# Hybrid attention block: x read transposed, products from its first block of channels, 1/rms applied on evacuation, memory keys and values beside the GLA heads

### Which function is being tuned?

```
h = rmsnorm(x, norm_pre_w)                       # x * w / rms(x)
dq, dk, dv, gq, gk, gv, g_lr, mq, gate = split(h @ w_in)
a     = dilated_attention(dq / 8, dk, dv, rel_bias)        # 12 heads of 64
decay = log_sigmoid(g_lr @ w_gate2 + b_gate) / 16
o_gla = gla_attention(gq * 128**-0.5, gk, gv, decay, gla_norm_w)   # 4 heads, keys 128, values 256
kv    = rmsnorm(mem, mem_norm_w) @ w_mem_kv               # 256 memory tokens
o_mem = memory_attention(mq / 8, kv)                       # 4 heads of 64
y     = (concat(a, o_gla, o_mem) * silu(gate)) @ w_out
out   = x + rmsnorm(y, norm_post_w)
```

### Which lines change?

x also comes transposed from the host (x_t, sixteen blocks of 128 channels by 1,024 tokens, each core its own), and so does the memory (units mt). For each block of channels the kernel loads x_t, multiplies by the norm's weight, splits it, and multiplies it at once with a unit of q0, one of q1 and one of a new section xa (keys of GLA heads 0 and 1, and the low-rank inputs). Rows of x are still loaded, in halves, for the sums of squares alone. 1/rms goes in on evacuation: as a scalar for each row where tokens lie on partitions, and as a row spread over the partitions (a product of ones with a diagonal) where they lie along the free axis. ScalarE takes the root as Exp of half the Ln. Memory keys and values (mw) are multiplied later, among the GLA heads, whose steps are placed by a table of times. Cut to its core:

```diff
-    for name in ["mk0", "mk1", "mv"]:
-        out += units_of(name)
-    q0 = units_of("q0")
-    lr0 = units_of("lr0")
-    out += lr0[:2] + q0[:2] + lr0[2:] + q0[2:Q_EARLY] + units_of("lr1") + among(units_of("gk0"), q0[Q_EARLY:], 1, 3)
-    out += among(units_of("gk1") + units_of("gk2"), units_of("q1"), 2, 2)
-    out += among(units_of("gk3") + units_of("dk0"), units_of("q2"), 2, 1) + units_of("m0")
+    for k in range(KT):
+        out += [("q0", k), ("q1", k), ("xa", k)]
+    out += FILL + units_of("m0")
     for d in range(1, MS):
...
+FILL = ([("gk2", 0), ("gk2", 1), *units_of("q2")[0:5], ("gk2", 2), *units_of("q2")[5:9], ("gk2", 3), *units_of("q2")[9:12],
+         ("gk3", 0), *units_of("q2")[12:16], ("gk3", 1), ("gk3", 2), ("gk3", 3)] + memory_units(0, 5)
...
+BY_DVE = [name in ("q0", "q1", "xa", "mt") or i % 2 == 1 and name[0] == "w" or name in GATES and (i % 4 == 1 or u - 1 in DV_ENDS)
+          or u > END["dk5"] + AHEAD and u % 2 == 1 for u, (name, i) in enumerate(UNITS)]
...
+HALF_AT, SQUARES_AT = {}, {}
+for _j, _k in enumerate((1, 2, 4, 5, 7, 8, 10, 11, 13, 14)):
+    HALF_AT[FIRST["q0"] + 3 * _k] = [_j]
+    SQUARES_AT[FIRST["q0"] + 3 * _k - 1] = [_j]
+HALF_AT[UNITS.index(("gk2", 1))], SQUARES_AT[UNITS.index(("q1", KT - 1))] = [10, 11, 12, 13], [10, 11, 12, 13]
+HALF_AT[FIRST["q2"] + 1], SQUARES_AT[UNITS.index(("xa", KT - 1))] = [14, 15], [14, 15]
+for _n in range(4):
+    HALF_AT[FIRST["q2"] + 4 + _n], SQUARES_AT[FIRST["q2"] + 3 + _n] = [X_HALVES + _n], [X_HALVES + _n]
+OWN_VAR, OWN_ROOT, OWN_INV = (UNITS.index(("q0", k)) for k in (5, 6, 7))
+X_NORM = UNITS.index(("gk2", 0))
+X_SPREAD_AT = (UNITS.index(("gk2", 1)), 5)
+MEM_VAR, MEM_ROOT, MEM_INV = (UNITS.index(("gk3", n)) for n in (1, 2, 3))
+MEM_SPREAD_AT = (UNITS.index(("gk3", 3)), KT - 1)
...
+HEAD_US = (10.5, 30.7, 51.0, 71.0)
+STAGE_US = (0.0, 0.0, 0.6, 3.6, 5.0, 6.2, 7.6, 14.0, 18.0)
+KEYS_IN_US, SPLIT_US = -4.0, -3.0
+STEP_US = {"gk2": 1.39, "gk3": 1.39, "q2": 0.7, "mw": 1.39, "dk0": 0.96}
...
+    out = {}
+    for h, head in enumerate(HEAD_US):
+        for stage, us in enumerate(STAGE_US):
+            when = head + us + {G_KEYS_IN: KEYS_IN_US, G_SPLIT: SPLIT_US}.get(stage, 0)
+            if stage == G_KEYS_IN and h == 0:
+                continue
+            u, k = next(((u, k) for t, u, k in at if t >= when), at[-1][1:])
+            out.setdefault((u, k), []).append((h, stage))
+    return out
+GLA_AT = gla_stages()
...
+            def columns(k):
+                sp.dma_start(xta[:, k, :], x_t[k, :, 0:TOK_A]).then_inc(xt_in[k], 16)
+                sp.dma_start(xtb[:, k, :], x_t[k, :, TOK_A:SEQ]).then_inc(xt_in[k], 16)
...
+            def half(j):
+                if j >= XS:
+                    sp.wait_ge(x_sq, j - XS + 1)
+                n, c = HALVES[j]
+                src = mem[n * P:(n + 1) * P, :] if n < 2 else x[(n - 2) * P:(n - 1) * P, :]
...
+            def columns_hi(k):
+                if k == 0:
+                    act.wait_ge(cols_in, 16)
+                act.wait_ge(xt_in[k], 32)
+                act.activation(hTa_hi[:, k, :], xta[:, k, :], ACT.Copy, scale=cols[:, k:k + 1]).then_inc(xt_hi, 1)
+                act.activation(hTb_hi[:, k, :], xtb[:, k, :], ACT.Copy, scale=cols[:, k:k + 1]).then_inc(xt_hi, 1)
...
+            def spread_x():
+                act.wait_ge(bias_stored, 16)
+                act.wait_ge(spread, 1)
+                act.activation(invb[:, 0:512], ps[:, SPREAD_BANKS[0], :], ACT.Copy).then_inc(spread_act, 1)
+                act.wait_ge(lr_normed, 1)
+                act.activation(lr4[0:64, :], lrn, ACT.Copy).then_inc(lr_act, 1)
+                act.activation(lr4[96:128, :], lrn[0:32, :], ACT.Copy).then_inc(lr_act, 1)
...
-                    act.activation(kT_hi[:, 0:h], ps[:, DK_BANK[name], 0:h], ACT.Copy).then_inc(k_hi, 1)
-                    last = act.activation(kT_hi[:, h:KEYS], ps[:, DK_BANK[name] + 1, 0:h], ACT.Copy)
+                    for q in range(2):
+                        act.wait_ge(k_norm, 2 * j + q + 1)
+                        last = act.activation(kT_hi[:, q * h:(q + 1) * h], kTn[:, q * h:(q + 1) * h], ACT.Copy)
+                        if q == 0:
+                            last.then_inc(k_hi, 1)
                 elif kind == "g":
...
+                if name == "mt":
+                    for c in range(2):
+                        t, k = slice(c * MEM, (c + 1) * MEM), KT + 2 * i + c
+                        last = dve.scalar_tensor_tensor(low(u)[:, t], raw(u)[:, t], cols[:, k:k + 1], hi[:, t], ALU.mult, ALU.subtract)
+                    last.then_inc(lo_dve, 1)
+                elif name == "xa":
...
+            def wide_inverse_root(c, chain):
+                v, r, t, out_ = (a[:, c] for a in (var, root_, tmp, inv))
+                dve.reciprocal(out_, r).then_inc(chain, 1)
+                dve.wait_ge(chain, 1)
+                dve.tensor_tensor(t, out_, v, ALU.mult).then_inc(chain, 1)
+                dve.wait_ge(chain, 2)
+                dve.scalar_tensor_tensor(t, t, -0.5, out_, ALU.mult, ALU.mult).then_inc(chain, 1)
+                dve.wait_ge(chain, 3)
+                dve.scalar_tensor_tensor(out_, t, 1.5, out_, ALU.add, ALU.mult).then_inc(chain, 1)
+                dve.wait_ge(chain, 4)
...
+                dve.wait_ge(ident_made, 1)
+                dve.tensor_tensor(to.rearrange("p (b c) -> p b c", c=P), ident[:, :].unsqueeze(1).to_broadcast([P, n, P]),
+                                  inv[:, first:first + n].unsqueeze(2).to_broadcast([P, n, P]), ALU.mult).then_inc(diag_made if n > 2 else mem_diag, 1)
+            def x_norm():
+                dve.wait_ge(x_root, 2)
+                wide_inverse_root(slice(2, ROWS), x_inv)
+                dve.tensor_tensor(inv2[:, :], inv[:, 2:ROWS], inv[:, 2:ROWS], ALU.mult).then_inc(x_inv, 1)
+                diagonals(diag[:, :], NBLK, 2)
...
+            def spread_x():
+                dve.wait_ge(bias_stored, 16)
+                dve.wait_ge(spread, 1)
+                dve.tensor_copy(invb[:, 512:SEQ], ps[:, SPREAD_BANKS[1], :]).then_inc(spread_dve, 1)
+                dve.wait_ge(spread_act, 1)
+                dve.wait_ge(spread_dve, 1)
+                dve.tensor_tensor(lrn, ps[0:64, LR_BANK:LR_BANK + 2, :].rearrange("p a c -> p (a c)"), invb[0:64, :], ALU.mult).then_inc(lr_normed, 1)
+                dve.wait_ge(lr_act, 1)
+                dve.tensor_tensor(lr4[64:96, :], lrn[0:32, :], r32(lr4[0:32, :]), ALU.subtract).then_inc(lr_dve, 1)
             def evac(name):
...
-                    dve.wait_ge(k_hi, j + 1)
-                    dve.tensor_tensor(kT_lo[:, 0:h], ps[:, DK_BANK[name], 0:h], r32(kT_hi[:, 0:h]), ALU.subtract)
+                    h, factors = KEYS // 2, invk if j else invb
+                    if j == 1:
+                        dve.wait_ge(invk_set, 1)
+                    for q in range(2):
+                        dve.tensor_tensor(kTn[:, q * h:(q + 1) * h], ps[:, DK_BANK[name] + q, 0:h], factors[:, q * h:(q + 1) * h], ALU.mult).then_inc(k_norm, 1)
+                    dve.wait_ge(k_hi, j + 2)
+                    dve.tensor_tensor(kT_lo[:, 0:h], kTn[:, 0:h], r32(kT_hi[:, 0:h]), ALU.subtract)
...
+                if kind == "mw":
+                    rows, t = mem_unit(k), slice(k % 2 * MEM, (k % 2 + 1) * MEM)
+                    lo_ready(pe, rows)
+                    mhi, mlo = w_hi[:, rows % PARTS, t], low(rows)[:, t]
+                    for n in range(2):
+                        out_, c = ps[:, MK_BANK, n * MEM:(n + 1) * MEM], slice(n * P, (n + 1) * P)
+                        pe.matmul(out_, hi_[:, c], mhi, start=first and n == 0, stop=False)
+                        pe.matmul(out_, hi_[:, c], mlo, start=False, stop=False)
+                        pe.matmul(out_, lo_[:, c], mhi, start=False, stop=final and n == 1)
+                    for b in range(2):
+                        out_, c = ps[:, MV_BANK, b * MEM:(b + 1) * MEM], slice(b * P, (b + 1) * P)
+                        vhi, vlo = hi_[:, MEM:2 * MEM], lo_[:, MEM:2 * MEM]
+                        pe.matmul(out_, mhi[:, c], vhi, start=first and b == 0, stop=False)
+                        pe.matmul(out_, mhi[:, c], vlo, start=False, stop=False)
+                        mm = pe.matmul(out_, mlo[:, c], vhi, start=False, stop=final and b == 1)
+                    return mm
...
+                for h in range(2):
+                    c = slice(h * P, (h + 1) * P)
+                    mm = key_products(all_tokens(GK_BANK[f"gk{h}"]), hi_[:, c], lo_[:, c], first, final)
+                    if final:
+                        mm.then_inc(keys_done, 1)
+                if first:
+                    pe.wait_ge(bias_copied, 1)
+                return key_products(all_tokens(LR_BANK), hi_[:, LR_AT:LR_AT + P], None, first, final)
...
-                if n == 2:
-                    pe.wait_ge(bias_copied, 1)
-                for k in range(KT):
-                    if n > 0 and k % 4 == 0:
...
```

(167 more changed lines are left out.)

509 lines of the change are left out of this document (217 added, 292 removed).

### What does the profiler show before the change?

How to read it: one execution, slowest core, us unless ns; L and a number is a source line. 1 busy time by engine, 2 the same in 40 slices (tenths; PEclk the granted TensorE clock), 3 DMA queues, 4 the chain that set the end, 5 groups by cost and what they waited for, 6 DMA issues and landing times.

```text
span 716.1 us, 10791 instructions; the slowest of 8 cores (704.8 to 716.1 us)
## 1 busy us (share of the span) xinstructions
PE 671.4 (94%) x4022; PEld 588.7 (82%) x4022; DVE 277.5 (39%) x514; ACT 347.8 (49%) x638; POOL 408.7 (57%) x340
## 2 busy tenths in 40 slices
PE   5988999989999799898999999999999999999994
PEld 3777788878889667677789999999998999999773
DVE  3799601556473821112122222231132222232587
ACT  4777542736356443334444445544545333433565
POOL 0564666546553363444554557656777666765873
PEclk9999999999999999999999999999999999999998
DMA  8975384414322178888854454544656534328672
GB/s 249 319 209 167 86 179 120 122 60 132 77 76 86 59 158 136 198 186 206 225 159 137 145 165 148 174 150 148 190 171 165 153 102 154 117 74 273 187 251 77
DMA packets 66857, 110.84 MB, mean 155 GB/s; under 512 B 14472, under 2 KB 24776, under 8 KB 65397
## 3 DMA queue, kind: packets, MB, share of 16 engines
q1 hardware_dynamic: 62766, 93.79, 48.4%
q10 hardware_dynamic: 2040, 11.58, 5.2%
q0 software_dynamic: 2000, 4.79, 2.4%
HBM read 109.03 MB, written 6.99 MB: 162 GB/s over the span
## 4 chain that ended last, share of the span: by engine, by line
PE 67%; DVE 10%; DMA 9%; ACT 5%; issue 4%; POOL 2%; SPq 1%; DVEq 0%; ACTq 0%
PE ps L1320 21%; PE ps L1300 5%; PE ps L1302 5%; PE ps L1301 5%; DMA w_raw<-in_w_units 4%; PE ps L1281 4%; PE ps L1283 4%; PE ps L1282 4%; DMA w_raw<-in_x 4%; PE ps L1255 3%; PE ps L1257 3%; PE ps L1256 3%; DVE e L1057 2%; PE ps L1370 2%; ACT w_hi L646 1%
## 5 line engine op out<-in xcount | busy, mean ns | idle before, releaser
L579 POOL TENSOR_TENSOR w_lo<-w_raw,w_hi 128x512 fp32r<-128x512 f32 x261 | 348.8, 1357 | 261.3 <-ACT w_hi L646 259.9
L646 ACT ACTIVATE w_hi<-w_raw 128x512 fp32r<-128x512 f32 (+1 forms) x307 | 183.7, 620 | 184.1 <-DMA w_raw<-in_x 53.0
L1320 PE MATMUL ps<-hTa_hi,w_hi 128*128 128x352 f32 (+2 forms) x352 | 95.3, 344 | 0.8 <-POOL w_lo L579 0.8
L1320 PE MATMUL ps<-hTa_lo,w_hi 128*128 128x352 f32 (+2 forms) x352 | 90.4, 330 | 0.0
L899 DVE TENSOR_TENSOR w_lo<-w_raw,w_hi 128x512 fp32r<-128x512 f32 x45 | 50.2, 1119 | 97.9 <-ACT w_hi L646 97.7
L1300 PE MATMUL ps<-w_hi,hTa_hi 128*128 128x256 f32 x288 | 81.7, 284 | 0.0
L1302 PE MATMUL ps<-w_hi,hTa_lo 128*128 128x256 f32 x288 | 80.8, 280 | 0.0
L1301 PE MATMUL ps<-w_lo,hTa_hi 128*128 128x256 f32 x288 | 80.7, 280 | 0.0
L1320 PE MATMUL ps<-hTa_hi,w_lo 128*128 128x352 f32 (+1 forms) x320 | 79.5, 329 | 0.0
L1320 PEld LDWEIGHTS ps<-hTa_hi,w_hi 128*128 128x128 f32 x352 | 58.4, 189 | 6.3 <-DVE vhl L1006 1.0
L1320 PEld LDWEIGHTS ps<-hTa_lo,w_hi 128*128 128x128 f32 x352 | 59.1, 188 | 0.6
(11 more groups left out here) (227 smaller groups left out, 1243.4 us busy)
## 6 DMA issues: line engine op xcount, KB each, us to landing
w_raw<-in_w_units SPq DMA_DIRECT2D x274, 256.0 KB, 3.5
xs<-in_x ACTq DMA_DIRECT2D x8, 1024.0 KB, 8.7
w_raw<-in_x SPq DMA_DIRECT2D x32, 256.0 KB, 8.0
bias_tables<-bias_rows SPq DMA_DIRECT2D x12, 320.0 KB, 8.3
over_v<-in_w_units SPq DMA_DIRECT2D x14, 256.0 KB, 4.6
tab<-bias_tables POOLq DMA_DIRECT2D x12, 256.0 KB, 3.6
xs<-in_mem ACTq DMA_DIRECT2D x2, 1024.0 KB, 9.6
bias_tables<-bias_rows SPq DMA_DIRECT2D x12, 160.0 KB, 7.6
```

The costliest lines, as they stand in the source:

```text
L579: pool.tensor_tensor(low(u), raw(u), r32(w_hi[:, u % PARTS, :]), ALU.subtract).then_inc(lo_pool, 1)
L646: act.activation(dst, src, ACT.Copy).then_inc(hi_done, 1)
L1320: mm = pe.matmul(out_, wt, (thi, tlo)[part], start=first and n == 0 and opens, stop=final and n == len(passes) - 1 and closes)
```

### How fast was the old version?

| | |
|---|---|
| time, median of 3 (range) | 714.66 us (714.1 to 717.41) |
| profiled execution: span of the slowest core (all cores) | 716.1 us (704.8 to 716.1) |
| TensorE busy | 671.4 us, 94%, 4,022 products |
| VectorE, ScalarE, GpSimd busy | 277.5, 347.8, 408.7 us |
| DMA | 110.84 MB, mean 155 GB/s |
| mean granted TensorE clock, core 1 | 0.991 |

### What was predicted before the run?

The prediction priced the start of the first m product, with compute and DMA level in the first phase and TensorE's products plus waits after it: 714.7 - 35 + 3 is 683 us, range 670 to 698.

### Faster or slower?

Run time went up by 3.0%.

The kernel after takes 1.0305 times the kernel before (95% interval 1.0267 to 1.0344), 735.8 and 737.8 us against 714.4 us. (The chip has a slower state at a lower clock, in which two of the four executions, 745.5 and 790.2 us, fell; all ratios here leave such executions out.) The forecast was 683 us, range 670 to 698.

The account below looks back on a forecast made before the run.

Parts of the forecast that it names:

- The first stretch: Before the heads: sixteen channel blocks, 83 us compute and 85 us DMA, 9 us until the first product; ends near 97 us.
- 95 us for the remaining 206,000 columns: Before m: TensorE's time for the rest, namely gk2, gk3, q2, memory and dk0.
- 18 us of products of the four GLA heads: Between the first stretch and m: TensorE's products in four GLA heads, about 18 us.
- 3 us of spreading 1/rms: Ahead of m: products spreading 1/rms over the partitions, 3 us.
- I add 12 us of waits for four heads: Gate product to scores: 17.6 us passed before, the table of times leaves 14; 12 us of waits added.
- the 225 of the sum: Predicted start of the first m product: 225 us against 260 before, 35 us less.
- the transposes and the row chain: Kernel start: 160 transposes, 23.6 us, go, with an 8.0 us wait for first rows and the row chain behind it.
- the strongest way to slower: First phase limited by DMA: 25 MB at 160 GB/s take 157 us, kernel near 755 us; slower overall 0.05.
- The 3 us given back for dilated keys and values: Behind m's start: another VectorE step before the dilated keys' split and twice the value evacuation instructions cost 3 us.

### Why was the prediction wrong?

**The main cause of the 3%** is two waits of TensorE that the change made: 13.0 us for 1/rms of the last rows of x, and 20.6 us for splits of the memory tokens. In both kernels four GLA heads run one after the other ahead of m, and m can't start before the last. The first head started at 133.6 us against 128.0, because TensorE stood 13.0 us (10.3 to 11.1 on four other cores) for the last rows. And the heads took 146.0 us against 132.2, because the memory products beside them waited 20.6 us for splits that stood in the queues behind the heads' own steps. 5.6 and 13.8 us make the 19.4 us by which m starts later; behind it nothing was lost. Shown by experiment: without the loads of the last rows the kernel took 14 us less, with a quarter of the memory units 11 us less, with both 26 us less, a ratio of 0.994.

**Why no gain was left with both waits closed.** The change took work off TensorE and moved 34 us of query and key products (q1 and the keys of the second head, at 0.46 ns a column) ahead of the first head. From the first head to m TensorE's work fell from 121 to 101 us, and with both waits closed the heads took 134.7 us, no less than the 132.2 before. Taking another 18 us of memory products out of that kernel changed nothing (0.996, heads 135.3 us); some 11 us came back as idle time and 8 as lower clock. So beside the last two heads, where these products lie, TensorE's work isn't what sets the time.

**The first stretch** was said to end near 97 us with compute and DMA level. It ended at 103.1: the first product of a block came at 11.9 us instead of 9, when the low part of its weights was ready, and sixteen blocks took 91 us instead of 88, with the DMA engines at 96 to 101% and 258 to 313 GB/s between 20 and 80 us. Up to 100 us the DMA engines moved 28 MB, where 25 were counted for the whole stretch. Right in kind, 6 us short.

**The step that failed** is the sum behind it: 95 us for the remaining 206,000 columns, 18 us of products of the four GLA heads, 3 us of spreading 1/rms, and "I add 12 us of waits for four heads", together 128 us. The work of TensorE was sized right and the waits were not. From 103.1 to 279.6 us are 176.5; TensorE is idle for 48.2 of them and loses 13.5 to the lower clock (in stretches of 2 us, busy time times one minus the granted clock), and 114.8 remain for the work counted as 116. So the term "12 us of waits" measured 48.2 us: 13.0 for the diagonal that spreads 1/rms, 20.6 in the memory section, 14.6 elsewhere. A term for the clock, 13.5 us, was missing. Closing the two big waits wouldn't have saved the forecast: with the last row loads left out and a quarter of the memory units, m still started at 257.4 us, 32 us behind the 225 of the sum.

**Why the waits were missed.** The wait for the diagonal was left out though the diff shows it: the last halves of the rows are issued behind the squares of those before them in four buffers, and between them and the product lie two table loads, an inverse root and the diagonal. What the diff doesn't show is the 7.0 us that ScalarE stood for weights ahead of these squares. The waits of the heads were read from one distance, 17.6 us from the gate product to the scores in the fourth head, as if TensorE alone were to be kept busy over it. The four heads of the kernel before took 21.0, 19.9, 17.6 and 17.6 us there, those of the kernel after 23.2, 19.1, 33.0 and 23.2, where the table of times leaves 14. ScalarE and VectorE make the splits of the weights too, in one order with the head's steps, and only four units are split ahead. A unit of GLA keys lasts 5.6 us on TensorE, one of memory weights 1.4, and a unit of memory tokens stands in the stream behind the two units of weights that need it. The Trainium skill, "PSUM — Partial Sum Buffer", section "Engine vs sequencer instructions", says that the queues of ScalarE, VectorE and GpSimd are strictly first in, first out. The trace agrees: a low part of 0.87 us, its high part ready at 205.5 us, came at 212.5, behind 5.9 us of scans and 1.3 us after them. Leaving out the low parts of the memory tokens gave 11 us, and TensorE then waited 7.2 us for ScalarE.

**What the prediction had right**: the transposes and the row chain did go, nothing was lost behind m, and the strongest way to slower that it named, a first stretch limited by DMA to 160 GB/s, didn't come. The danger it named was the wrong one: the waits came from the queues of the engines that split, not from a slow DMA. The 3 us given back for dilated keys and values weren't seen: 454.1 us behind the start of m against 455.9.

**Open.** With both waits closed the heads still lie 31 to 37 us apart. How much of that is the chain of a head (23.2, 19.1, 15.6 and 14.6 us from gate product to scores), how much its steps' places among the products, and how much the splits of the weights beside it (6 us of waits for GpSimd's low parts) wasn't tried.

### What carries over to other kernels?

Before pricing work taken off the busiest engine, find the serial chain beside it, here from head to head: if its distances don't shrink, products removed or moved ahead of it only leave the busiest engine idle beside it. When splits or other feeding work share an engine's queue with such a chain, count how many microseconds of the busiest engine the units prepared ahead last, and compare that with the chain's longest step: when short units stand beside a long scan, they run out first. A statistic that joins late needs its last input early enough for the whole way: load, sum, root, spread. A load that waits for a buffer holds up every load behind it in the same queue.

### What did the runs show of the hardware?

- TensorE's clock in the kernel after: 1.00 up to 115 us, 0.53 and 0.50 in the next two stretches of 5 us, in which TensorE stood still for the diagonal, and 0.61 in the one behind them, when it worked again. 0.50 and 1.00 are the two levels, 1.2 and 2.4 GHz. With products of no use in that hole it stayed at 1.00. The kernel with neither the last row loads nor three quarters of the memory units had mean clocks of 0.969 to 0.978 on its cores. With 18 us of products removed from it they were 0.958 to 0.963, and what busy time lost to the lower clock between 98 us and m rose from 7.9 to 15.7 us. What is taken off TensorE beside a chain can come back as slower products.
- VectorE beside GpSimd: the five scans of a head (the third) took 5.91 us in the kernel after, with GpSimd making low parts for 4 us of them, and 3.46 us in the kernel without the last row loads and with a quarter of the memory units, where GpSimd made none after the first 1.1 us. The product of that head's keys (128x1024) took 2.36 and 1.21 us in the same two; in the kernel after a low part of GpSimd had started 0.01 us before it. The Trainium skill, "SBUF — State Buffer", section "SBUF: two separate sides", says that VectorE with two SBUF inputs and GpSimd contend for one pair of ports, which one holds for a whole instruction while the other waits; these durations agree.
- Two table loads of 1.28 us each, for Ln and Exp in one root of eight numbers, were more than the arithmetic of that root on ScalarE (0.21 us twice).
